# A two-layer decoder trunk: output bias added by transfers, attention transposed by a transfer, a new order at the change of layers

## The edit

- `b_out` is added in layer 0: after a block of `h` has landed in `h1d`, a transfer issued by GpSimd adds the 128 bias rows to it there. The bias matmul, its operands and their preparation are gone.
- The gated attention's transpose is a transfer from `attn` to a new tile `aT`; the gate is computed on GpSimd from `aT`, no longer on VectorE from PSUM.
- Both halves of a block's output projection stand in the period three after its scores.
- The rotary tables of queries and keys are loaded separately and earlier, the first projections of layer 1 stand in another order, and the first load of `qT` is cut in two.

```diff
-    order = [("k", -1, 0), ("v", -1, 0)] + [("q", 0, j) for j in range(6)] + [("k", 0, 0), ("v", 0, 0)]
-    order += [("q", 0, j) for j in range(6, 8)] + [("z", 0, c) for c in range(4)]
+    order = [("k", -1, 0), ("v", -1, 0)] + [("q", 0, j) for j in range(4)] + [("k", 0, 0)]
+    order += [("q", 0, j) for j in range(4, 8)] + [("v", 0, 0)] + [("z", 0, c) for c in range(4)]
...
-            period = [("sv", n, 0), ("pt", b, 0), ("op", d, 1), ("sv", n, 1), ("fill", 0, 0), ("pt", b, 1), ("fill", 0, 0),
-                      ("fa", c, 0), ("fill", 0, 0), ("fill", 0, 0), ("sv", n, 2), ("op", c, 0), ("sv", n, 3)]
+            period = [("sv", n, 0), ("pt", b, 0), ("op", d, 0), ("sv", n, 1), ("fill", 0, 0), ("pt", b, 1), ("fill", 0, 0),
+                      ("fa", c, 0), ("fill", 0, 0), ("fill", 0, 0), ("sv", n, 2), ("op", d, 1), ("sv", n, 3)]
...
-            period = [("sv", n, 0), ("pt", b, 0), ("op", d, 1), ("sv", n, 1), ("fill", 0, 0), ("fill", 0, 0), ("fa", c, 0),
-                      ("sv", n, 2), ("pt", b, 1), ("fill", 0, 0), ("sv", n, 3), ("op", c, 0), ("fill", 0, 0)]
+            period = [("sv", n, 0), ("pt", b, 0), ("op", d, 0), ("sv", n, 1), ("fill", 0, 0), ("fill", 0, 0), ("fa", c, 0),
+                      ("sv", n, 2), ("pt", b, 1), ("fill", 0, 0), ("sv", n, 3), ("op", d, 1), ("fill", 0, 0)]
             if n == 0:
-                period.insert(1, ("fill", 0, 0))
+                period.insert(0, ("fill", 0, 0))
...
-STEP_US = {"sv": 0.75, "pt": 0.0, "fa": 0.5, "op": 1.95, "k": 1.75, "q": 1.75, "z": 1.75, "v": 1.85}
+STEP_US = {"sv": 0.75, "pt": 0.0, "fa": 0.0, "op": 1.95, "k": 1.75, "q": 1.75, "z": 1.75, "v": 1.85}
 AFTER = {
-    "k": [("ACT", "kc", 0.1), ("SP", "kx", 0.8), ("POOL", "kr", 3.0), ("ACT", "kd", 14.0)],
-    "q": [("DVE", "rt", 0.1), ("ACT", "qc", 0.1), ("POOL", "qa", 1.7), ("SP", "qd", 1.5)],
+    "k": [("ACT", "kc", 0.1), ("SP", "kx", 0.8), ("POOL", "kr", 3.0), ("ACT", "kd", 14.0), ("SP", "tk", 14.0)],
+    "q": [("DVE", "rt", 0.1), ("ACT", "qc", 0.1), ("POOL", "qa", 1.7), ("SP", "qd", 1.5), ("SP", "tq", 3.0)],
...
-    "fa": [("DVE", "ga", 0.1)],
+    "fa": [("SP", "fa", 0.1), ("POOL", "ga", 4.8)],
...
@@ sync, end of layer 0 @@
                 e.wait_ge(*mm.of(("z",) + last_unit))
-                e.dma_start(out=vec[:], in_=vec_d).then_inc(*sig["vecd"].inc(0))
                 e.wait_ge(*sig["ys0"].of(0))
                 e.dma_start(out=yL[:, 1, 0, :, :].rearrange("p k t -> p (k t)"), in_=y1_d[0]).then_inc(
                     *sig["yl4"].inc(-1))
+                for g in range(3):
+                    e.wait_ge(*sig["tb%d" % g].of(0))
+                tables_k(-1)
+                tables_q(0)
+                e.dma_start(out=vec[:], in_=vec_d).then_inc(*sig["vecd"].inc(0))
...
@@ sync, layer 1 @@
-            if what == "tab" and i < NT1:
-                tables(i)
+            if what == "tq" and i + 1 < NT1:
+                tables_q(i + 1)
+            if what == "tk" and i + 1 < NT1:
+                tables_k(i + 1)
...
-                    e.dma_start(out=qT[:, i % 2, :, :], in_=q_d[i % 2]).then_inc(*sig["qr%d" % (i % 2)].inc(i))
+                    if i == 0:
+                        e.dma_start(out=qT[:, 0, :, 0:128], in_=q_d[0, :, :, 0:128]).then_inc(*sig["qr0"].inc(0))
+                        e.dma_start(out=qT[:, 0, :, 128:512], in_=q_d[0, :, :, 128:512]).then_inc(*sig["qr2"].inc(0))
+                    else:
+                        e.dma_start(out=qT[:, i % 2, :, :], in_=q_d[i % 2]).then_inc(*sig["qr%d" % (i % 2)].inc(i))
...
+            if what == "fa":
+                e.wait_ge(*sig["nrm"].of((i, 3)))
+                if i:
+                    e.wait_ge(*sig["gate"].of(i - 1))
+                e.dma_start(out=aT[:], in_=attn[:, i % 2, :], transpose=True).then_inc(*sig["aTd"].inc(i))
...
@@ tensor, layer 1 @@
-            if what == "fa":
-                e.wait_ge(*sig["nrm"].of((i, 3)))
-                transposes(("aT", i), [("gate", i)], attn[:, i % 2, :], [5])
...
-                e.matmul(out=ps[:, b, :], lhsT=ones[0:65, :], rhs=bo[0:65, 512 * j:512 * j + 512], start=True, stop=False)
                 for kc in range(8):
                     r = e.matmul(out=ps[:, b, :], lhsT=ag[:, i % 3, kc, :], rhs=w1[:, W1_O + kc, 512 * j:512 * j + 512],
-                                 start=False, stop=kc == 7)
+                                 start=kc == 0, stop=kc == 7)
...
@@ vector, layer 1 @@
-            if what == "ga":
...
-                tt(ag[:, i % 3, :, :], ps[:, bank_of[("aT", i)], :].bitcast(BF16).rearrange("p (k t) -> p k t", k=8),
-                   zg[:, t % 3, :, 128 * st:128 * st + 128], ALU.mult).then_inc(*sig["gate"].inc(i))
...
@@ gpsimd @@
+        def add_bias(b):
+
+            e.wait_ge(*sig["hs%d" % hslot[b]].of(b))
+            e.dma_start(out=h1_d[128 * (b - 1):128 * b, :], in_=rowc_d[:, R_BOUT:R_BOUT + 1024],
+                        accum_op=ALU.add).then_inc(*sig["hb%d" % (b % 4)].inc(b))
...
+            if what == "n1T" and b >= 2:
+                add_bias(b - 1)
+        add_bias(32)
...
+            if what == "ga":
+                t, st = divmod(i, 4)
+                e.wait_ge(*sig["aTd"].of(i))
+                e.wait_ge(*sig["zs"].of((t, 7)))
+                if i >= 3:
+                    e.wait_ge(*mm.of(("op", 1, i - 3, 1)))
+                e.tensor_tensor(out=ag[:, i % 3, :, :], in0=aT[:], in1=zg[:, t % 3, :, 128 * st:128 * st + 128],
+                                op=ALU.mult).then_inc(*sig["gate"].inc(i))
```

More of the change, by code:

```diff
@@ L90 @@
     "ident", "ropd", "foldV", "whist", "chist", "yTd", "y1d", "scan", "pcor", "pool", "abig", "cu", "v1", "v2",
-    "gz", "resid", "init1", "neg", "cmb", "mx", "nm", "den", "rcp", "nrm", "gate", "rt", "vd",
+    "gz", "resid", "init1", "neg", "cmb", "mx", "nm", "den", "rcp", "nrm", "rt", "vd",
     "idf", "mtri", "rs0", "rs", "uhead", "utail", "wtail", "chead", "ctail", "bmul", "ka", "kb", "kr", "kcy", "qad",
-    "dm", "pu", "pl", "bout", "fin",
+    "dm", "gate", "pu", "pl", "fin",
 )
 DMAS = (
-    ["cstd", "pcd", "rowd", "vecd", "fgd", "posd", "xh"] + ["tb%d" % i for i in range(3)] + ["x%d" % i for i in range(8)]
+    ["cstd", "pcd", "vecd", "fgd", "posd", "xh"] + ["hb%d" % i for i in range(4)] + ["tb%d" % i for i in range(3)] + ["x%d" % i for i in range(8)]
     + ["wl%d" % i for i in range(15)] + ["hs%d" % i for i in range(8)] + ["ys%d" % i for i in range(2)]
     + ["yl%d" % i for i in range(8)] + ["tq%d" % i for i in range(2)] + ["tk%d" % i for i in range(2)]
-    + ["qd%d" % i for i in range(8)] + ["qr%d" % i for i in range(2)]
-    + ["xk%d" % i for i in range(2)] + ["pT%d" % i for i in range(2)]
+    + ["qd%d" % i for i in range(8)] + ["qr%d" % i for i in range(3)]
+    + ["xk%d" % i for i in range(2)] + ["pT%d" % i for i in range(2)] + ["aTd"]
 )
@@ L225, in layer1_orders @@
         if what == "sv" and j == 0 and i < NB1:
-            if i % 4 == 0:
-                orders["SP"].append((now, no, ("tab", i // 4 + 1, 0)))
             if i % 4 == 1:
@@ L232, in layer1_orders @@
             if i == 0:
-                orders["POOL"].append((now, no, ("bo", 0, 0)))
+                orders["POOL"].append((now, no, ("fg", 0, 0)))
                 orders["SP"].append((now, no, ("hl", -1, 0)))
@@ L250, in layer1_orders @@
                 continue
-            if name == "rt" and j >= 2 or name == "qc" and j < 2 or name == "qa" and j != 1 or name == "qd" and j == 0:
+            if name == "rt" and j >= 2 or name == "qc" and j < 2 or name in ("qa", "tq") and j != 1 or name == "qd" and j == 0:
                 continue
-            when = now + lag
+            when = now + (min(lag, 6.0) if i < 0 else lag)
             if name == "zs" and (i, j // 4) != (0, 0):
@@ L358, in write_program @@
     attn = sbuf(a1, "attn", [128, 2, 1024], BF16)
+    aT = sbuf(a1, "aT", [128, 8, 128], BF16)
     junk = sbuf(a1, "junk", [128, 1024], BF16)
     zg = sbuf(a1, "zg", [128, 3, 8, 512], BF16)
-    bo = sbuf(a1, "bo", [128, 1024], BF16)
-    ones = sbuf(a1, "ones", [128, 128], BF16)
     ag = sbuf(a1, "ag", [128, 3, 8, 128], BF16)
@@ L365, in write_program @@
     fgr = sbuf(a1, "fgr", [128, 1024], F32)
-    brest = zg[:, 2, 0:4, :].rearrange("p c t -> p (c t)").bitcast(F32)
-    bpart = zg[:, 2, 4:6, :].rearrange("p c t -> p (c t)")
     a1.close()
@@ L445, in load_x, with tables_q, tables_k @@
                 *sig["x%d" % hslot[b]].inc(b))
+        def tables_q(i):
+            if i:
+                e.wait_ge(*sig["rt"].of((i - 1, 1)))
+            for g, lo in enumerate((0, 16)):
+                src = table_rows(lo, 8, 128 + 512 * i, 512)
+                e.dma_start(out=tq[:, g, :], in_=custom_ap(src, [[0, 16], [TL, 8], [1, 512]])).then_inc(
+                    *sig["tq%d" % g].inc(i))
+        def tables_k(i):
+            t0, n = (0, 128) if i < 0 else (128 + 512 * i, 512)
+            if i >= 0:
+                e.wait_ge(*sig["kb"].of(i - 1))
```

(40 more changed lines are left out.)

## What the kernel has to compute

```python
for layer in range(DEPTH):                       # DEPTH = 2, D_MODEL = 1024
    y = rms_norm(h, norm_g[layer])
    if layer % 2 == 0:
        h = h + even_mixer(y, ...)               # projection to 6144, pool and conv groups, gate, w_out
    else:
        h = h + odd_mixer(y, ...)
return rms_norm(h, final_norm_g)

def odd_mixer(y, cos, sin, w_in, b_in, sinks, w_out, b_out):
    proj = y @ w_in + b_in
    q, k, v, z = jnp.split(proj, ...)            # 16 query heads of 64, 2 key and value heads
    q = partial_rotary(q, cos, sin)
    k = partial_rotary(k, cos, sin)
    attn = sliding_window_gqa_sinks(q, k, v, sinks)   # window 128, blocks of 128 queries
    return (attn * jax.nn.silu(z)) @ w_out + b_out
```

## The kernel as it stood

| what | value |
|---|---|
| median of 3 runs | 1611.1 us (1610.46 to 1706.15) |
| profiled execution, its own time | 1608.04 us |
| span of its slowest core | 1606.5 us |
| TensorE matmul busy | 1475.8 us (92%) |
| VectorE busy | 862.5 us (54%) |
| ScalarE busy | 710.7 us (44%) |
| GpSimd busy | 539.0 us (34%) |
| change of layers | at about 1015 us of the span |

### One profiled run, no edit

The page is one execution under the profiler, slowest core; times in us unless marked ns, Lnnn a source line. Parts: engine busy times, 40 slices in busy tenths (PEclk is TensorE's granted clock), DMA queues, the critical chain, the costliest instruction groups (busy, mean ns, idle before and its releaser), DMA issues.

```text
span 1606.5 us, 30487 instructions; the slowest of 8 cores (1598.8 to 1606.5 us)
## 1 busy us (share of the span) xinstructions
PE 1475.8 (92%) x8776; PEld 722.7 (45%) x8776; DVE 862.5 (54%) x1596; ACT 710.7 (44%) x1399; POOL 539.0 (34%) x923
## 2 busy tenths in 40 slices
PE   3989999999999999999998899768999998999875
PEld 2444444444444444444446444324444444444432
DVE  3346455454464464464455445235776676767663
ACT  3234343343343243253334322235656676676662
POOL 2321121221231231221213231163546645656454
PEclk9999999999999999999999999889999999999987
DMA  7992300201201101102003009463675667566631
GB/s 153 183 184 44 111 1 34 99 1 53 79 1 73 60 14 73 46 14 79 1 16 118 20 7 173 159 180 106 119 187 146 162 172 149 145 176 139 145 99 66
DMA packets 113994, 152.19 MB, mean 95 GB/s; under 512 B 72760, under 2 KB 81688, under 8 KB 109992
## 3 DMA queue, kind: packets, MB, share of 16 engines
q1 hardware_dynamic: 109656, 124.67, 28.8%
q0 software_dynamic: 3744, 25.17, 9.3%
q10 hardware_dynamic: 432, 0.41, 0.1%
HBM read 106.02 MB, written 51.00 MB: 98 GB/s over the span
## 4 chain that ended last, share of the span: by engine, by line
PE 77%; DMA 6%; issue 5%; DVE 4%; ACT 3%; POOL 3%; SPq 1%; DVEq 0%; POOLq 0%; ACTq 0%
PE ps L589 40%; PE ps L669 14%; PE ps L684 10%; PE ps L769 5%; PE ps L596 2%; PE ps L730 2%; DMA y1s<-wpl 2%; DMA tq<-tabd 1%; PE ps L748 1%; DMA PF<-P 1%; ACT P L776 1%; DMA XP<-Kc 1%; PE ps L750 1%; POOL h L1322 1%; DVE ag L916 1%
## 5 line engine op out<-in xcount | busy, mean ns | idle before, releaser
L589 PE MATMUL ps<-yT,we 128*128 128x512 bf16 (+1 forms) x3456 | 695.2, 362 | 4.8 <-DVE yT L916 2.7
L589 PEld LDWEIGHTS ps<-yT,we 128*128 128x128 bf16 x3456 | 321.0, 98 | 362.3 <-issue 10.3
L684 PE MATMUL ps<-yL,w 128*128 128x512 bf16 (+1 forms) x1096 | 257.0, 387 | 11.0 <-DVE rt L919 10.1
L669 PE MATMUL ps<-wo,big 128*128 128x512 bf16 x1056 | 235.0, 381 | 4.0 <-DVE big L916 3.1
L776 ACT ACTIVATE P<-ps,nm 128x128 bf16<-128x128 f32 x512 | 145.1, 374 | 75.1 <-DVE nm L919 74.1
L916 DVE TENSOR_TENSOR h<-ps,h 128x512 f32<-128x512 f32 x130 | 89.8, 691 | 155.6 <-PE ps L669 130.5
L684 PEld LDWEIGHTS ps<-yL,w 128*128 128x128 bf16 x1096 | 104.9, 100 | 131.7 <-issue 23.5
L669 PEld LDWEIGHTS ps<-wo,big 128*128 128x128 bf16 x1056 | 102.6, 98 | 124.0 <-issue 8.3
L1233 POOL TENSOR_TENSOR big<-SW,SZ 128x512 bf16<-128x512 f32 (+1 forms) x72 | 84.8, 1177 | 219.3 <-DVE SW L916 217.7
L919 DVE SCALAR_TENSOR_TENSOR SZ<-SU,cstt,SZ 128x512 f32<-128x512 f32 (+1 forms) x144 | 101.8, 707 | 79.1 <-ACT SZ L776 67.5
L916 DVE TENSOR_TENSOR SU<-ps,SZ 128x512 f32<-128x512 f32 (+1 forms) x72 | 46.6, 647 | 173.5 <-PE ps L589 148.0
(11 more groups left out here) (112 smaller groups left out, 1558.4 us busy)
## 6 DMA issues: line engine op xcount, KB each, us to landing
h<-x_ext SPq DMA_DIRECT2D x33, 512.0 KB, 7.6
h1d<-h SPq DMA_DIRECT2D x32, 512.0 KB, 2.9
h<-h1d SPq DMA_DIRECT2D x32, 512.0 KB, 5.5
out<-h SPq DMA_DIRECT2D x32, 512.0 KB, 3.1
y1d<-y1s SPq DMA_DIRECT2D x33, 256.0 KB, 2.1
yL<-y1d SPq DMA_DIRECT2D x33, 256.0 KB, 4.8
we<-wB POOLq DMA_DIRECT2D x8, 1024.0 KB, 15.5
qd<-qs SPq DMA_DIRECT2D x64, 128.0 KB
```

Of the source, the lines that this page charges most:

```text
L589: r = e.matmul(out=ps[:, b, 0:n], lhsT=wk[:, kc, :], rhs=src(kc), start=kc == 0, stop=kc == 7)
L669: r = e.matmul(out=ps[:, bk, :], lhsT=big[:, kc, 128 * st:128 * st + 128], rhs=wo[:, kc, 512 * nh:512 * nh + 512], start=o == 0, stop=o == 15)
L684: r = e.matmul(out=ps[:, b, 0:n], lhsT=wk[:, kc, :], rhs=src(kc), start=kc == 0, stop=kc == 7)
```

## Forecast, written ahead of the run

The prediction took TensorE to set the pace in layer 1's steady part. From 1611 us it took 40 for layer 1 and 12 at the change of layers, added 4 at the end: 1563 us, range 1535 to 1595.

## On the chip

Slower: a run takes 2.9% more time than it did.

The changed kernel takes 1657.4 us (median of 4 runs, 1654.32 to 1659.09), against 1610.5 us for the kernel before on the same chip: a ratio of 1.0292, 95% interval 1.0269 to 1.0315. It is slower by 47 us. In some executions the cores of a die run at a lower clock and the whole takes longer, as in the one of 1706.15 us of the kernel before; every median and ratio from here on leaves them out. The span of the profiled execution is 1654.7 us.

A forecast was written before the change was run, and what follows sets the result against it.

The forecast's parts named there:

- 36 us gained in the sum: Layer 1 and its end: about 40 us gained, less some 4 us for the longer end.
- "I count nothing for" the bias transfers: Layer 0: bias transfers run beside a TensorE busy for 98 per cent, transfer share 0.22; counted as no cost.
- 61 us off TensorE, a third given back: Layer 1: bias matmuls, attention transposes and PSUM bank waits leave TensorE, 61 us; a third returns as waits elsewhere.
- the 40 us: Layer 1: gain left of 61 us taken off TensorE after a third comes back as waits.
- The end some 4 us longer: End of the kernel: the last block's transpose by a transfer adds some 4 us.
- 12 us at the change of layers: Change of layers: rotary tables asked for earlier, against waits of 3.7 and 16.5 us; 12 us gained.
- The way to the other side: Layer 1: masks or score transposes queued behind gate or transfer stop TensorE about 2 us a block, 64 us; near 1620 us.

## Looking back

### Why the prediction was wrong

The forecast was 1563 us, 48 us faster. The measured time is 47 us slower, and the main cause is double. The 32 transfers that add the bias in HBM cost 33 us: with them alone left out the kernel took 1622.4 us instead of 1657.4 us. The attention's new way (transpose by a transfer, gate on GpSimd, output projection up to a period later) costs 31 us: with it alone undone the kernel took 1623.1 us. (The costs come from ratios to the kernel before, taken beside each, and are uncertain by 6 to 7 us, so it is open which of the two is the larger.) What is left of the change with neither was worth 17 us: 1591.0 us against 1607.6 us. So the forecast is off by some 67 us in layer 1 and its end (36 us gained in the sum, 31 us lost on the chip), by 33 us in the bias transfers, and by 5 us the other way in the rest.

**"I count nothing for" the bias transfers: wrong, by 33 us.** The step compared a share of busy time (transfer engines at 0.22, TensorE at 98 per cent in layer 0) with a new load and found room. That nearly holds for layer 0 itself. From 500 to 900 us the share is 0.34 with the transfers and 0.13 without, and layer 0's last output projections begin 7 us later. But the last five transfers fall where 6.5 MB of weights, the stores of `h` and `y1` and layer 1's first loads are already under way. There the transfer engines are at 0.98, for 181 to 185 GB/s, where the kernel before has 0.79 and then 0.27:

```profile
1000.00:1020.00 20.00, 14.03 (x83) 7.01 (x81) 5.03 (x6) 5.63 (x8) 2.49 (x5) 0.94 0.98 181
1020.00:1040.00 20.00, 11.95 (x64) 6.45 (x64) 5.66 (x9) 1.51 (x2) 3.50 (x5) 0.72 0.98 185
```

GpSimd shows the form that the loss took. These rows of its timeline are of the kernel after:

```profile
1023.82 0.94 POOL L1173 DMA_DIRECT2D h1d<-rowc  x1 [14.77 <-DMA h1d<-h]
1024.47 0.58 POOL L1189 TENSOR_SCALAR rstd<-ss 128x1 f32<-128x1 f32 x1
...
1045.97 0.81 POOL L1173 DMA_DIRECT2D h1d<-rowc  x1 [17.73 <-DMA h1d<-h]
1049.81 0.45 POOL L1252 TENSOR_TENSOR Kc<-Kc,tk 32x128 f32<-32x128 f32 x1 [3.02 <-DMA XP<-Kc]
```

Each bias transfer waits until its block's store has landed, and the norm of layer 0's last block and the keys of layer 1 stand behind it in GpSimd's order. TensorE then waited 13.3 and 13.5 us. Whoever stops reading here would blame the order. But with the last five transfers put behind the keys and queries, these waits vanished and TensorE waited 34.8 us for the queries, whose load took 36.2 us, and the time was 1661.0 us. The transfers' cost finds whatever stands beside them; with all 32 left out, block 0 got to its softmax 25 to 26 us earlier. The Trainium skill, page "DMA: Bandwidth & Descriptors", section "Issuing engines are not separate DMA queues", says that transfers of all issuing engines run on the same 16 engines and interleave. The trace of this kernel agrees: beside the five transfers issued by GpSimd a load of 256 KB issued by SyncE took 36.2 us, and 5.3 us where they were not beside it.

**61 us off TensorE, a third given back: wrong, and the largest error.** The work and the waits did go from where they were, but nothing of the 40 us came. The steady part did not get shorter: from the softmax of block 0 to that of block 24 it is 388.0 us before and after, by the medians of eight cores. With only the bias matmuls dropped and the new start kept, it is 389.0 us. On the slowest core TensorE's busy time fell by 6.5 us in that stretch and its idle time rose by as much, and one wait, that of the projection of the values for ScalarE to empty its PSUM bank, grew from 1.5 to 8.4 us. So TensorE's 94 per cent of busy time was no proof that its work sets the pace; the order in which engines answer one another does too. What sets it was not isolated: only a gate cut to an eighth, which leaves work out, made the stretch shorter (383.1 us). The dropped bias matmuls seem to pay in the last seven blocks alone, 103.3 us before and 100.7 us with them gone and the attention part undone.

The sum also took the wait for the gate away with its PSUM bank, while the output projection waits for the gate under any arrangement. On VectorE, right behind the transposes, it came in 0.7 us; on GpSimd it comes in its turn. In the last seven blocks TensorE waited 30.0 us for it instead of 3.5 us. These are GpSimd's rows ahead of a gate in the changed kernel:

```profile
1540.71 1.09 POOL L1289 TENSOR_SCALAR_AFFINE_SELECT PU<-PF 128x1024 bf16<-128x1024 bf16 x1 [10.68 <-DMA PF<-P]
...
1542.82 2.34 POOL L1312 TENSOR_TENSOR h<-h,fgr 128x1024 f32<-128x1024 f32 x1
...
1545.29 1.09 POOL L1289 TENSOR_SCALAR_AFFINE_SELECT PU<-PF 128x1024 bf16<-128x1024 bf16 x1
...
1547.39 2.12 POOL L1299 TENSOR_TENSOR ag<-aT,zg 128x1024 bf16<-128x1024 bf16 x1
```

GpSimd first stands 10.7 us for a transposed block of probabilities. Then two pairs of masks and the final multiply go ahead, and TensorE resumes at 1549.76 us after a wait of 6.06 us. The transfer of this attention had been issued at 1534.26 us, and such transfers land in 4.2 us (median), so it was no longer what the gate waited for. But it had delayed what GpSimd stood for. This is the chain of the kernel after from VectorE's division to GpSimd's mask (start us, us, what):

```profile
1533.34 0.43 DVE attn L913
...
1534.26 1.25 SPq L562
...
1535.72 1.32 SPq L556
...
1537.24 4.12 DMA PF<-P
...
1541.75 0.35 POOL PL L1291
```

SyncE stood for the division, issued the attention's transfer (L562) and only then the transfers of the probabilities (L556), whose last group ScalarE had finished by 1528.9 us, as its rows read. So both strict orders, SyncE's and GpSimd's, lie in the path of one gate. With the gate alone moved to VectorE the kernel took 1641.2 us, which is 13 us of the 31 us back (uncertain by 11 us); the other 18 us belong to the transfer's way and the later output projection, which no run took apart.

**"The end some 4 us longer": wrong by the size.** Blocks 24 to 31 take 119.0 us instead of 95.7 us, and from the softmax of block 31 to the end it is 46.8 us instead of 32.0 us. Of this 2 us come with the bias transfers, in a way that was not found. The projections of a later tile that fill TensorE elsewhere are used up there, so every detour of a block lies open, seven times and not once. With the gate on VectorE and the transfer kept, blocks 24 to 31 took 102.6 us, with the gate cut to an eighth 105.8 us, with TensorE's transposes back 91.4 us. The granted clock makes it worse. From 1525 us to the end it was 0.71 in the kernel after, and 0.84 from 1502 us to the end before.

**12 us at the change of layers: right, if somewhat small.** Without the bias transfers and with the attention part undone, block 0 got to its softmax at 1065.5 us instead of 1080.2 us, 14.7 us earlier (19.3 us by the medians of the eight cores). GpSimd's preparation of the bias rows, which is gone too, was not taken apart from the new order. In the changed kernel the bias transfers hid this gain.

**The way to the other side** was named as a strict order on GpSimd and SyncE that stops TensorE about 2 us in each block, and a time of 1620 us. The mechanism exists, as the chain above shows, but nearly all of its price was paid in the last seven blocks and behind them, and the other half of the loss, the bias transfers, had no rival in the forecast at all.

### What to carry to other kernels

A low share of busy time over a whole stage says nothing of the place where the last transfers of the stage land: price a transfer where transfers are dense, by the other transfers that it makes late. When work moves from a free engine to one with a strict order, count what stands ahead of it there, and count it once for each block in the part of the program that has nothing left to fill with. When a part is taken off the busiest engine, ask which wait ends last in a period before its busy time is counted as a gain. And when a change moves the mark by which stages are cut, cut them by a second mark that stays.

### What the runs showed of the hardware

A transfer that adds into HBM is dear. In the profile's list of queues the software queue moved 24.64 MB in the kernel without them and 41.42 MB in the changed kernel, and the time of its packets rose from 9.2% of 1624.5 us to 18.9% of 1654.7 us. That is about 163 us of all 16 engines for the 32 of them (16.78 MB), or 5.1 us each; by the shares of 17.1% to 18.4% in the four other kernels that have them it is 4.1 to 4.9 us. The 24.64 MB of loads cost 149 us, which is 3.2 us for the same 512 KB.

An engine can be held for long where it issues a transfer. SyncE needed 15.7 us to issue four loads of `yL` at the end of layer 0 in the kernel without bias transfers, and 16.4 us in the changed kernel; the kernel before, which had no table loads ahead of them, needed 1.99 us. On the eight cores it was 12.5 to 16.4 us in the first two and 2.0 to 2.6 us in the kernel before. No run left the table loads alone out, so that they are the cause is read from the order and not shown. The next store of `h` so went out at 1004.8 us in the changed kernel and at 988.6 us in the kernel before.

After a wait TensorE runs at the lower of its two levels for a while: these two rows of the changed kernel's timeline are eight matmuls of the same form, before and after a wait of 3.1 us.

```profile
1340.81 1.89 PE L768 MATMUL ps<-w,ag 128*128 128x512 bf16 x8
...
1348.19 3.25 PE L768 MATMUL ps<-w,ag 128*128 128x512 bf16 x8 [3.08 <-POOL ag L1299]
```

The eight take 1.89 us at the full clock of 2.4 GHz and 3.25 us partly at 1.2 GHz, so the wait costs at least 1.4 us more than its own length. From 1348 to 1354 us the granted clock was 0.72, and in the 6 us before and the 6 us behind it 1.00. The Trainium skill, page "TensorE: Matmul & The Clock Gate", section "What's actually happening", says that the throttled state is the default and that activity releases it; the trace agrees as far as it goes, with the lower level after the wait and the full one once TensorE was busy again.
